# Hybrid decoder trunk on eight cores: early bias tables over x, value products in column halves, residual sums read from PSUM, paired FFN sums, two squares on TensorE

## The chip, the cores and the metric

The kernel runs on the eight cores of one Trainium2 chip, each with its own copy of the program and no exchange between them. The metric is the device time in microseconds of the slowest core. Engines are named as in the profile: PE is TensorE (PEld its weight loads), DVE VectorE, ACT ScalarE, POOL GpSimd, SP SyncE, which issues nearly all loads. SBUF is the memory on the chip that all engines share, PSUM holds what TensorE writes.

## The reference, cut to what matters

Sequence 1024, width 1024, two layers. Layer 0 mixes a gated spatial branch with sparse attention, layer 1 is a convolution module; each is followed by a SwiGLU FFN of 2816 hidden columns.

```python
def layer_norm(x, g, b, eps=1e-5):
    mu = jnp.mean(xf, axis=-1, keepdims=True)
    var = jnp.mean(jnp.square(xf - mu), axis=-1, keepdims=True)
    ...
# in nsa, for a block of 128 queries; 8 heads, 2 key/value heads, head width 64
    o_c = softmax(q kc + bias_c) vc          # 63 compressed blocks
    o_s = softmax(q ks + bias_s) vs          # selected blocks
    o_w = softmax(q kw + bias_w) vw          # window of 512
    o = g[..., 0:1] * o_c + g[..., 1:2] * o_s + g[..., 2:3] * o_w
def hybrid_mixer(x, ...):
    uv = jax.nn.gelu(h[..., :2 * A_WIDTH])
    a_out = spatial_gating(uv[..., :A_WIDTH], uv[..., A_WIDTH:], ln_g, ln_b, w_s, b_s)
    ...
    return jnp.concatenate([a_out, b_out], axis=-1) @ w_out
def swiglu(x, w_gate, w_up, w_down):
    return (jax.nn.silu(x @ w_gate) * (x @ w_up)) @ w_down
for layer in range(2):
    y = hybrid_mixer(x, ...) if layer == 0 else conv_module(x, ...)
    x = layer_norm(ALPHA * x + y, norm_mix_g[layer], norm_mix_b[layer])
    x = layer_norm(ALPHA * x + swiglu(x, ...), norm_ffn_g[layer], norm_ffn_b[layer])
```

(The three lines for o_c, o_s and o_w are shortened; bias is a table of 32 distance buckets by 8 heads.)

## The kernel before

Each core computes 128 of its own tokens, and in layer 0 the 32 before them too (the halo, for the convolution): TM is 128, TX is 160. For attention it computes keys and values of all 1024 positions up to its own tokens. Data lie with features on the 128 partitions and tokens along a row; KT is 8, the number of feature tiles.

**Weights as a stream.** Weights come in chunks of 128 x 1024 float32. SyncE loads a chunk into one of 4 raw buffers (9 once attention is over), as soon as the split of the chunk four places earlier is done. ScalarE casts it to w_hi (float32r), VectorE (GpSimd for a few) subtracts to get w_lo (bf16). A linear product then has two parts: w_hi times the activation's high and low part together (the second tile of the bank, columns t to 2t, gets the low part's), and w_lo times the activation in bf16. So a result is the sum of two pieces in one PSUM bank: ScalarE copies the second to the tile half (lo_copy), VectorE adds half and the first (total). Each engine runs a program of its own, written in order by hand, with semaphores between them; linear_ahead says how many chunks ScalarE and VectorE split by which step.

**The stretch ahead of attention.** The bias table goes to a scratch in DRAM, and is read back in a skewed form, one load of 512 KB in pieces of 512 bytes per head (nbias) and four smaller ones per halo unit (nbias_h). nbias lies over x_r, the copy of x that keys, values and the gating input (gv) read, so SyncE waits for gv_full before the first table. Its order is: chunks up to ("u", 0), table 0, chunks ("u", 1) to ("u", 3), the other tables, chunks of w_out. GpSimd adds a mask to each table's compressed part (nbias_c), and then masks ws_t and normalises v_gm, on which the spatial product of the gated branch waits.

**Attention.** There are ten units: for each key/value head four heads with 128 queries each, and a halo unit that holds 32 queries of the four heads. For a unit TensorE forms logits in PSUM; VectorE adds the bias and takes the minimum (`tensor_tensor_reduce`, signs are turned); ScalarE takes the exponent with its sum; VectorE scales by gate over sum; TensorE transposes the result in four groups of up to four tiles, ScalarE copies a group to probs_t, and TensorE multiplies each tile by the 64 value columns of the head. All 14 products of a unit add up in the same 64 partitions of one bank (`rows`), the lower half for an even head and the upper for an odd one. Then ScalarE copies the result to cat_r, VectorE subtracts and casts. values(u, n) of a unit stand in turn with transposes of the group two ahead, and logits of unit u + 2 stand behind values(u, 1). The spatial product stands inside logits(5) and logits(6).

**Projections behind it.** For w_out, down0, conv_out and down1 (outputs), each of the 8 output tiles m is added to the residual res, the tile is squared on ScalarE, and squares 0 to 6 are added on VectorE (square_sum); TensorE forms the mean over features with the matrix mean_w (norm_share per tile) and the mean square from the sum and the eighth square (norm_squares). The FFN forms per f a gate and an up tile: total, silu, product, then parts (h_r high and low, h_b) that down reads.

## Time and profile before

| | us |
|---|---|
| median of 3 runs | 609.17 (608.59 to 613.08) |
| profiled execution, its own time | 611.14 |
| its span on the slowest core (core 1), first to last instruction | 609.4 |
| TensorE busy, weight loads busy | 541.8, 473.1 |
| VectorE, ScalarE, GpSimd busy | 465.8, 372.7, 74.2 |
| loads from HBM | 108.26 MB |

The times below are microseconds from the start of the span of core 1. Columns of busy time in a stretch can hide that another engine sets the pace in its neighbour stretch, so they are to be read one stretch at a time. A row of instructions gives start, duration, engine, line, operation, output and inputs with their shapes, the count of instructions that are merged, and in brackets the idle time before it with what ended it. A float32 matmul shows as two records.

### The profile page before, as it was taken

What the parts mean: (1) busy time and instruction counts of PE and PEld (TensorE: products, weight loads), DVE (VectorE), ACT (ScalarE), POOL (GpSimd) and SP (SyncE); (2) the same over time, 40 slices, a digit from 0 to 9 for tenths busy, and PEclk for the clock granted to TensorE, in tenths of its full rate; (3) what the DMA queues carried; (4) which work ended last, traced back from release to release, by engine and by line L of the source; (5) the groups of instructions that cost most, each with busy time, mean ns of one, the idle gap of its engine ahead of it and who ended that gap; (6) DMA issues with size and microseconds to landing.
All of it is one profiled execution on the core that took longest, in us unless ns stands there. A gap on an engine that the chain in (4) does not pass through costs nothing.

```text
span 609.4 us, 11804 instructions; the slowest of 8 cores (596.4 to 609.4 us)
## 1 busy us (share of the span) xinstructions
PE 541.8 (89%) x4394; PEld 473.1 (78%) x4394; DVE 465.8 (76%) x1078; ACT 372.7 (61%) x771; POOL 74.2 (12%) x93
## 2 busy tenths in 40 slices
PE   5999999689799998999997998897788799997894
PEld 4557997567577786998896997797678698887893
DVE  2663405486776578899998698899997889999596
ACT  3452416386577466777686757723428688887673
POOL 5100001120612210344400000003000000000000
PEclk9899999799999997999998999999899699998898
DMA  7861412888400276589899596352440549999561
GB/s 216 271 223 33 144 34 52 182 166 166 163 2 1 104 237 213 166 259 286 261 284 305 170 309 243 105 162 82 139 139 36 174 144 314 329 335 317 200 197 35
DMA packets 39845, 109.63 MB, mean 180 GB/s; under 512 B 3667, under 2 KB 14803, under 8 KB 39619
## 3 DMA queue, kind: packets, MB, share of 16 engines
q1 hardware_dynamic: 39040, 106.41, 57.4%
q0 software_dynamic: 640, 2.09, 1.1%
q8 instruction: 35, 0.57, 0.4%
q10 hardware_dynamic: 108, 0.38, 0.3%
q14 instruction: 22, 0.18, 0.1%
HBM read 108.26 MB, written 0.60 MB: 179 GB/s over the span
## 4 chain that ended last, share of the span: by engine, by line
PE 36%; DVE 35%; issue 10%; ACT 7%; SPq 6%; DMA 3%; POOL 2%; ACTq 0%; DVEq 0%
DVE w_lo L392 12%; PE ps L614 9%; PE ps L522 5%; DVE sum_f L1226 4%; PE ps L621 4%; PE ps L548 4%; SPq L452 4%; PE ps L725 3%; DVE conv_y L1419 2%; SPq L455 2%; PE ps L530 2%; ACT w_hi L383 2%; DVE late_lo L392 2%; DVE conv_odd L1419 2%; PE ps L711 2%
## 5 line engine op out<-in xcount | busy, mean ns | idle before, releaser
L392 DVE TENSOR_TENSOR w_lo<-w_raw,w_hi 128x1024 bf16<-128x1024 f32 x78 | 94.5, 1230 | 27.7 <-ACT w_hi L383 27.5
L383 ACT CAST w_hi<-w_raw 128x1024 fp32r<-128x1024 f32 (+1 forms) x85 | 86.4, 1035 | 13.1 <-DMA w_raw<-in_weights 12.7
L392 DVE TENSOR_TENSOR w_lo<-late_raw,w_hi 128x1024 bf16<-128x1024 f32 x75 | 92.5, 1243 | 1.0 <-ACT w_hi L383 1.0
L614 PE MATMUL ps<-act_r,w_hi 128*128 128x320 f32 (+1 forms) x480 | 87.3, 323 | 6.4 <-DVE q_f L1228 5.5
L614 PEld LDWEIGHTS ps<-act_r,w_hi 128*128 128x128 f32 (+1 forms) x480 | 73.1, 192 | 7.1 <-DVE q_f L1228 5.7
L383 ACT CAST w_hi<-late_raw 128x1024 fp32r<-128x1024 f32 x75 | 77.2, 1040 | 0.0
L945 ACT COPY half<-ps 128x160 f32<-128x160 f32 (+2 forms) x133 | 36.0, 276 | 38.0 <-PE ps L621 38.0
L614 PE MATMUL ps<-h_r,w_hi 128*128 128x320 f32 (+1 forms) x304 | 51.2, 322 | 7.4 <-ACT w_hi L383 6.2
L614 PE MATMUL ps<-act_r_m,w_hi 128*128 128x256 f32 x352 | 53.9, 295 | 1.0 <-DVE act_r_m L1361 0.7
L614 PEld LDWEIGHTS ps<-h_r,w_hi 128*128 128x128 f32 x304 | 46.5, 211 | 9.0 <-ACT w_hi L383 7.7
L1585 POOL TENSOR_SCALAR_AFFINE_SELECT diag<-cols 128x512 f32<-128x512 f32 (+2 forms) x36 | 31.9, 919 | 163.9 <-PE ps L808 114.5
L621 PE MATMUL ps<-act_b,w_lo 128*128 128x160 bf16 (+1 forms) x480 | 43.0, 236 | 6.3 <-DVE w_lo L392 5.6
L614 PEld LDWEIGHTS ps<-act_r_m,w_hi 128*128 128x128 f32 x352 | 46.7, 195 | 1.5 <-issue 0.8
L621 PEld LDWEIGHTS ps<-act_b,w_lo 128*128 128x128 bf16 (+1 forms) x480 | 32.5, 99 | 13.7 <-DVE w_lo L392 9.4
L808 PE MATMUL ps<-conv_x,diag 128*128 128x128 f32 x242 | 31.5, 293 | 7.4 <-DVE conv_x L1446 4.3
L725 PE MATMUL ps<-probs_t,v_sel_win 128*64 128x128 f32 x256 | 36.0, 280 | 1.3 <-ACT probs_t L1051 0.7
L522 PE MATMUL ps<-x_r,w_hi 128*128 128x512 f32 (+1 forms) x128 | 33.4, 417 | 4.2 <-DVE x_r L389 2.7
L808 PEld LDWEIGHTS ps<-conv_x,diag 128*128 128x128 f32 x242 | 30.4, 208 | 8.2 <-issue 6.1
L522 PEld LDWEIGHTS ps<-x_r,w_hi 128*128 128x128 f32 x128 | 25.2, 205 | 13.5 <-DVE x_r L389 6.2
L1051 ACT COPY probs_t<-ps 128x512 f32<-128x512 f32 (+1 forms) x38 | 19.5, 516 | 24.2 <-PE ps L711 24.2
L725 PEld LDWEIGHTS ps<-probs_t,v_sel_win 128*64 128x64 f32 x256 | 26.9, 136 | 7.9 <-issue 6.4
L1152 ACT ACTIVATE silu_f<-sum_f 128x160 f32<-128x160 f32 (+1 forms) x44 | 14.2, 324 | 29.4 <-DVE sum_f L1226 29.2
(235 smaller groups left out, 1062.6 us busy)
## 6 DMA issues: line engine op xcount, KB each, us to landing
w_raw<-in_weights SPq DMA_DIRECT2D x94, 512.0 KB, 6.1
late_raw<-in_weights SPq DMA_DIRECT2D x88, 512.0 KB, 6.1
w_raw<-in_x_t SPq DMA_DIRECT2D x8, 512.0 KB, 6.1
nbias<-bias_scratch SPq DMA_DIRECT2D x8, 512.0 KB, 14.7
w<-in_w SPq DMA_DIRECT2D x1, 1024.0 KB, 9.2
nbias_h<-bias_scratch SPq DMA_DIRECT2D x8, 112.0 KB, 8.3
res<-in_x_own POOLq DMA_DIRECT2D x1, 640.0 KB, 7.9
gm_gb<-in_gmlp_gb POOLq DMA_DIRECT2D x1, 512.0 KB, 11.2
```

Of the source, the lines that this page charges most:

```text
L383: nc.scalar.copy(out, raw).then_inc(hi_done, 1)
L392: e.tensor_tensor(lo_part(c, 0, c.cols), raw, hi_part(c, 0, c.cols), ALU.subtract).then_inc(c.lo[0], 1)
L452: sp.dma_start(nbias[:, h], bass.AP(scratch, h * SEGS, [[1, P], [SEG, KT], [1, P]])).then_inc(nbias_in[u], 16)
L522: nc.tensor.matmul(ps[:, banks[h], 0:n], hi_part(c, k * P, (k + 1) * P), x_r[:, x, k, t0 + h * n:t0 + (h + 1) * n], start=(k == 0 and x == ...
L548: nc.tensor.matmul(out, x_r[:, x, k, t * P:(t + 1) * P], hi_part(c, *cut), start=(k == 0 and x == 0), stop=False)
L614: nc.tensor.matmul(ps[0:m, b, 0:2 * t], hi_part(c, o_, o_ + m), x(k)[0], start=(k == 0), stop=False)
L621: last = nc.tensor.matmul(ps[0:m, b, 0:t], lo_part(c, o_, o_ + m), x(k)[1], start=False, stop=(k == tiles - 1))
L725: last = nc.tensor.matmul(ps[rows, b, 0:P], v, probs_t[0:w, gi % 3, j * P:(j + 1) * P], start=(n == 0 and j == 0), stop=(n == 3 and j == l ...
L808: last = nc.tensor.matmul(taps_sum(c), diag[c][:, j, :], conv_x[:, c, CONV_W - 1 - j:CONV_W - 1 - j + TM], start=(j == 0), stop=(j == PE_T ...
L945: ins = nc.scalar.copy(out, src)
L1226: ins = nc.vector.tensor_tensor(out, src, other, ALU.add)
L1585: last = nc.gpsimd.affine_select(out=diag[c][:, at:at + n, :], in_=cols[:, t0:t0 + n].unsqueeze(2).broadcast_to([P, n, P]), compare_op=ALU ...
```

## The change

Five parts are joined.

1. The halo tables become slots 6 and 7 of nbias, whose layout is by key tile first, so that slots 0 to 5 of a key tile lie over the first 768 tokens of x's high part; the tables of heads 6 and 7 lie behind (nbias_late). SyncE issues tables 0 to 3 behind vt_full 6 and ahead of the gates and u chunks, the other tables behind ("u", 3). The square root for v_rstd moves from ahead of the q copies to unit 1, and GpSimd adds each compressed bias in two operations. VectorE folds the row mask into the gates once, and scales by two column scalars in one operation.
2. The products of a unit alternate between the two column halves. ScalarE copies the odd half out (o_odd), VectorE adds the even half (o_sum), and two heads share one copy to cat_r, one subtraction and one cast.
3. In outputs() VectorE reads both pieces from PSUM, and the convolution's bias joins the second addition. lo_copy is gone there.
4. In the FFN one ScalarE copy and one VectorE addition serve gate and up, and one set of parts serves two f.
5. Squares 6 and 7 go to TensorE, and only squares 0 to 5 are added up; the last share of the mean stands between them.

```diff
         loads(after(("kwin", 0)))
         sp.dma_start(w1[:], a["w1"]).then_inc(w1_in, 16)
-        loads(after(("u", 0)))
+        loads(after(("q", 3)))
         sp.wait_ge(bias_out, 16)
+        sp.wait_ge(vt_full, KT - 2)
+        for u in range(G):
+            bias_of(u)
+        loads(after(("u", 3)))
         sp.wait_ge(gv_full, 2)
-        bias_of(0)
-        loads(after(("u", 3)))
-        for u in range(1, len(UNITS)):
+        for u in range(G, len(UNITS)):
             bias_of(u)
...
             for j, (_, w, branch, t) in enumerate(tiles[n]):
...
-                last = nc.tensor.matmul(ps[rows, b, 0:P], v, probs_t[0:w, gi % 3, j * P:(j + 1) * P],
-                                        start=(n == 0 and j == 0), stop=(n == 3 and j == len(tiles[3]) - 1))
+                at = ahead + j
+                last = nc.tensor.matmul(ps[at % 2 * DH:(at % 2 + 1) * DH, b, 0:P], v, probs_t[0:w, gi % 3, j * P:(j + 1) * P],
+                                        start=(at < 2), stop=(at >= total - 2))
...
+            pe.wait_ge(ln_sqsum, (KT - 3) * (e + 1))
             nc.tensor.matmul(ps[:, 7, 0:t], mean_w[:], sq_sum[:, 0:t], start=True, stop=False)
+            pe.wait_ge(ln_sq, KT * e + KT - 1)
+            nc.tensor.matmul(ps[:, 7, 0:t], mean_w[:], square[:, KT - 2, 0:t], start=False, stop=False)
+            norm_share(e, KT - 1)
...
         def outs(u):
             act.wait_ge(pv_done, 4 * u + 4)
-            for src, rows, tiles, cut in out_parts(u):
-                nc.scalar.copy(cat_r[rows, tiles, 0, cut], src).then_inc(o_hi, 1)
+            if u >= 2:
+                act.wait_ge(o_sum_ok, out_sums(u - 1))
+            nc.scalar.copy(o_odd[:, u % 2, :], ps[DH:P, 6 + u % 2, 0:P]).then_inc(o_odd_ok, 1)
+
+        def out_hi(u):
+            if u not in OUT_GROUPS:
+                return
+            src, tiles, cut = out_parts(u)
+            act.wait_ge(o_sum_ok, out_sums(u + 1))
+            nc.scalar.copy(cat_r[:, tiles, 0, cut], src).then_inc(o_hi, 1)
...
+                if n == 2 and u == 1:
+                    act.wait_ge(gv_var, 2)
+                    act.wait_ge(const_ok, 4)
+                    nc.scalar.activation(v_rstd[:], v_mean[:, :, 1], ACT.Sqrt, bias=eps[:]).then_inc(gv_sd, 1)
...
+                nc.vector.tensor_scalar(part, part, inv[:, u % 2, j:j + 1], gate[:, of:of + 1], ALU.mult,
+                                        ALU.mult).then_inc(p_norm, 1)
...
-                other, got = half[:, s % 4, 0:t], ps[:, lin_bank[name, m], 0:t]
-                dve.wait_ge(lo_out, s + 1)
+                other, got = ps[:, lin_bank[name, m], t:2 * t], ps[:, lin_bank[name, m], 0:t]
+                dve.wait_ge(lin_full, s + 1)
...
+            def total_pair(f):
+                s, b = COPY[f"gate{layer}", f], lin_bank[f"gate{layer}", f]
+                dve.wait_ge(lo_out, s + 2)
+                nc.vector.tensor_tensor(sum_f[:, (2 * f) % 4:(2 * f) % 4 + 2, 0:t], ps[:, b:b + 2, 0:t],
+                                        half[:, half_at(s):half_at(s) + 2, 0:t], ALU.add).then_inc(sum_done, 2)
...
             for f in range(FT):
-                total((f"gate{layer}", f), sum_f[:, (2 * f) % 4, 0:t])
-                if f:
-                    product(f - 1)
+                total_pair(f)
                 upto(linear_ahead[STEP[f"gate{layer}", f]], dve)
-                total((f"up{layer}", f), sum_f[:, (2 * f + 1) % 4, 0:t])
-                if f >= 2:
+                product(f)
+                if f % 2 == 0 and f > 1:
                     parts(f - 2)
...
```

On SyncE, ahead of attention, before. in_weights rows are chunks (the one of 192 columns is the gates), nbias and nbias_h the tables of main and halo units:

```order
L459 DMA w1_61<-in_w1 128x2048
L436 DMA w_raw_49<-in_weights 128x1024 x10
L436 DMA w_raw_49<-in_weights 128x192
L436 DMA w_raw_49<-in_weights 128x1024
L452 DMA nbias_99<-bias_scratch 128x8x128
L436 DMA w_raw_49<-in_weights 128x1024 x3
L452 DMA nbias_99<-bias_scratch 128x8x128 x3
L455 DMA nbias_h_100<-bias_scratch 32x7x128 x4
L452 DMA nbias_99<-bias_scratch 128x8x128 x4
L455 DMA nbias_h_100<-bias_scratch 32x7x128 x4
```

The same place on SyncE in the changed kernel:

```order
L472 DMA w1_61<-in_w1 128x2048
L449 DMA w_raw_49<-in_weights 128x1024 x10
L465 DMA nbias_101<-bias_scratch 128x8x128 x4
L449 DMA w_raw_49<-in_weights 128x192
L449 DMA w_raw_49<-in_weights 128x1024 x4
L468 DMA nbias_101<-bias_scratch 32x7x128 x4
L465 DMA nbias_101<-bias_scratch 128x8x128 x2
L465 DMA nbias_late_102<-bias_scratch 128x8x128 x2
L468 DMA nbias_101<-bias_scratch 32x7x128 x4
```

Four tables moved ahead of the gates and u chunks, and no table stands between u chunks.

On VectorE, in the first FFN, two f before:

```order
L392 TENSOR_TENSOR w_lo<-late_raw,w_hi 128x1024 [waits hi_done]
L1226 TENSOR_TENSOR sum_f<-ps,half 128x160 [waits lo_out]
L1476 TENSOR_TENSOR h_f<-sum_f,silu_f 128x160 [waits h_lo,sum_done,silu_ok]
L392 TENSOR_TENSOR w_lo<-late_raw,w_hi 128x1024 [waits hi_done]
L1226 TENSOR_TENSOR sum_f<-ps,half 128x160 [waits lo_out]
L1467 TENSOR_TENSOR h_r<-h_f,h_r 128x160 [waits h_hi]
L1469 CAST h_b<-h_f 128x160
```

The same place in the changed kernel:

```order
L398 TENSOR_TENSOR w_lo<-late_raw,w_hi 128x1024 [waits hi_done]
L1532 TENSOR_TENSOR sum_f<-ps,half 128x320 [waits lo_out]
L398 TENSOR_TENSOR w_lo<-late_raw,w_hi 128x1024 [waits hi_done]
L1539 TENSOR_TENSOR h_f<-sum_f,silu_f 128x160 [waits h_lo,silu_ok]
L398 TENSOR_TENSOR late_lo<-late_raw,late_hi 128x1024 [waits hi_done]
L1532 TENSOR_TENSOR sum_f<-ps,half 128x320 [waits lo_out]
L398 TENSOR_TENSOR w_lo<-late_raw,w_hi 128x1024 [waits hi_done]
L1539 TENSOR_TENSOR h_f<-sum_f,silu_f 128x160 [waits h_lo,silu_ok]
L1526 TENSOR_TENSOR h_r<-h_f,h_r 128x2x160 [waits h_hi]
L1527 CAST h_b<-h_f 128x320
```

The first seven rows are one f, the ten rows are two: a sum of 320 columns replaces two of 160, and the subtraction and the cast come once in two f.

On TensorE, at the end of w_out's norm, before (products of res with mean_w are shares of the mean):

```order
L621 MATMUL ps<-cat_b,w_lo 128x160 x7
L763 MATMUL ps<-res,mean_w 128x160 [waits sum_done] x3
L772 MATMUL ps<-sq_sum,mean_w 128x160 [waits ln_sqsum,o_lo]
L774 MATMUL ps<-square,mean_w 128x160 [waits ln_sq]
L490 MATMUL ps<-ident_b 128x128 [waits ln_var]
```

The same place in the changed kernel:

```order
L636 MATMUL ps<-cat_b,w_lo 128x160 x7
L778 MATMUL ps<-res,mean_w 128x160 [waits sum_done] x2
L787 MATMUL ps<-sq_sum,mean_w 128x160 [waits ln_sqsum,o_sum_ok]
L789 MATMUL ps<-square,mean_w 128x160 [waits ln_sq]
L778 MATMUL ps<-res,mean_w 128x160 [waits sum_done]
L792 MATMUL ps<-square,mean_w 128x160 [waits ln_sq]
L505 MATMUL ps<-ident_b 128x128 [waits ln_var]
```

The last share of the mean moved behind the sum of squares and the seventh square.

## Rows read from the trace of the kernel before

**Rows 1.** Cores: span and mean granted TensorE clock

```profile
core 1: 609.4 us, clock 0.956
...
core 4: 596.4 us, clock 0.970
```

**Rows 2.** Windows of core 1: stretch, length, busy time (instructions), PEclk, DMA share, GB/s

```profile
62.00:100.00 38.00, 38.00 (x265) 33.89 (x263) 12.02 (x16) 13.88 (x23) 0.00 (x0) 1.00 0.23 70
...
181.01:188.62 7.61, 7.61 (x53) 5.71 (x52) 6.10 (x20) 5.46 (x14) 0.00 (x0) 1.00 0.00 0
188.62:196.23 7.61, 7.61 (x53) 5.71 (x52) 4.75 (x17) 5.68 (x15) 1.34 (x3) 1.00 0.01 2
237.00:330.00 93.00, 87.50 (x757) 80.91 (x757) 89.57 (x187) 70.55 (x151) 26.34 (x30) 0.97 0.81 247
...
510.00:555.00 45.00, 44.32 (x450) 39.94 (x450) 45.00 (x99) 38.20 (x85) 0.00 (x0) 1.00 1.00 331
```

The engines stand in the order PE, PEld, DVE, ACT, POOL.

**Rows 3.** ScalarE in order of time, ahead of the u products

```profile
114.53 1.04 ACT L383 CAST w_hi<-w_raw 128x1024 fp32r<-128x1024 f32 x1 [5.86 <-DMA w_raw<-in_weights]
```

**Rows 4.** TensorE in order of time: first u product, first logits

```profile
117.12 2.50 PE L614 MATMUL ps<-act_r,w_hi 128*128 128x320 f32 x8 [5.48 <-DVE q_f L1228]
...
127.65 0.70 PE L684 MATMUL ps<-ks,qs_m 128*128 128x512 f32 x2
```

**Rows 5.** SyncE's queue in order of time, issue times

```profile
102.03 0.38 SPq L452 DMA_DIRECT2D nbias<-bias_scratch  x1
104.80 3.93 SPq L436 DMA_DIRECT2D w_raw<-in_weights  x3
108.77 9.88 SPq L452 DMA_DIRECT2D nbias<-bias_scratch  x3
...
124.37 12.27 SPq L452 DMA_DIRECT2D nbias<-bias_scratch  x4
136.68 9.27 SPq L455 DMA_DIRECT2D nbias_h<-bias_scratch  x4
```

**Rows 6.** Chain of waits: start, duration, what

```profile
78.36 1.83 PE ps L548 x16
...
145.08 9.49 DMA nbias_h<-bias_scratch
...
165.45 0.46 PE ps L668 x2
```

**Rows 7.** TensorE of core 4: first logits, first spatial product

```profile
120.92 1.17 PE L684 MATMUL ps<-ks,qs_m 128*128 128x512 f32 x4
...
154.75 0.39 PE L668 MATMUL ps<-ws_t,v_gm 128*128 128x128 f32 x2
```

**Rows 8.** TensorE: one group of value products and what follows

```profile
182.89 1.09 PE L725 MATMUL ps<-probs_t,v_sel_win 128*64 128x128 f32 x8
183.91 0.66 PE L711 MATMUL ps<-ident,probs 128*128 128x128 f32 x4
```

**Rows 9.** Weight loads of the same group

```profile
182.89 0.85 PEld L725 LDWEIGHTS ps<-probs_t,v_sel_win 128*64 128x64 f32 x8 [0.22 <-issue]
```

**Rows 10.** VectorE in layer 1's FFN, one period

```profile
522.06 0.28 DVE L1226 TENSOR_TENSOR sum_f<-ps,half 128x128 f32<-128x128 f32 x1
522.26 0.28 DVE L1467 TENSOR_TENSOR h_r<-h_f,h_r 128x128 fp32r<-128x128 f32 x1
...
522.60 1.22 DVE L392 TENSOR_TENSOR w_lo<-w_raw,w_hi 128x1024 bf16<-128x1024 f32 x1
...
525.27 0.28 DVE L1226 TENSOR_TENSOR sum_f<-ps,half 128x128 f32<-128x128 f32 x1
```

**Rows 11.** TensorE in the same period: starts of two products

```profile
524.31 1.20 PE L614 MATMUL ps<-act_r_m,w_hi 128*128 128x256 f32 x8
...
525.84 1.20 PE L614 MATMUL ps<-act_r_m,w_hi 128*128 128x256 f32 x8
```

**Rows 12.** VectorE in the last norm: first sum, variance

```profile
599.33 0.29 DVE L1396 TENSOR_TENSOR res<-res,half 128x128 f32<-128x128 f32 x1 [1.32 <-ACT half L945]
...
601.48 0.29 DVE L1366 TENSOR_TENSOR rstd<-ps,rstd 128x128 f32<-128x128 f32 x1 [0.36 <-PE ps L774]
```

217 lines of the change are left out of this document (121 added, 96 removed).

## Prediction

> **What bounds the kernel now.** I read the cores first, then busy time by stretch, then the chain of waits, then each engine's instructions in order where the chain turns. The slowest core spans 609.4 us and the fastest 596.4 [rows 1]; both do the same work, so some of the span is waiting that a luckier core is spared.
>
> No engine bounds the whole program. In attention TensorE does: it is busy in all 7.61 us of a main unit while VectorE has 4.8 to 6.1 and ScalarE 5.5 to 5.7 [rows 2]. In both FFNs VectorE does: 89.6 of 93 us in layer 0 and 45.0 of 45 in the middle of layer 1, where TensorE is close behind with 44.3 and the DMA engines are busy all the time [rows 2].
>
> Ahead of attention, queues do. ScalarE waits 5.86 us for a weight chunk [rows 3]; it is the chunk of ("u", 1), queued at 104.8 [rows 5], with the first bias table, queued at 102.0, ahead of it. The first u product waits 5.48 us for it, and runs at the lower clock after that wait (2.50 us for eight matmuls) [rows 4]. The tables follow on SyncE from 108.8 to 145.95 [rows 5], the last halo table lands at 154.57, GpSimd needs 10.9 us more to add the compressed bias and normalise v_gm, and TensorE's spatial product waits for that until 165.45 [rows 6]. Core 4, spared most of it, starts its first logits at 120.9 and the spatial product at 154.75 [rows 7].
>
> **Early tables, and what they free.** SyncE now issues tables 0 to 3 behind vt_full 6. The seventh token tile starts at 78.4 [rows 6], so that is some 24 us before the old place, and from 62 to 100 us the DMA engines were busy 0.23 of the time [rows 2]. The chunk of ("u", 1) still has to wait for its raw buffer (queued at 104.8 as before), but nothing slow is ahead of it: I take 3 to 5 us to landing for the 9.7 that it had, so the u products start near 111 and not 117, at the full clock, and the first logits at 120 for 127.65 [rows 4, 7]. This alone is not the gain, for the spatial product waits for the last table. From the end of the u loads to the end of its tables SyncE took 37.2 us [rows 5]. Counted in 512-byte pieces that was 7x1024 + 8x224 = 8960; now 5888 are left, so 24.4 us, and the last issue ends near 133.2. By the issue times of the last four tables and halos it is 135 to 139 (12.3 for four tables, 9.3 for the last halo, 5 to 9 for the first one). Landing took 8.6 us behind the issue [rows 5, 6] and GpSimd 10.9: the spatial product is ready between 152.7 and 158, say 154.3, nearer the count of pieces, since the queue ahead is empty now. TensorE gets there at 120 + 33.8 (as on core 4) = 153.8, less what its units shrink, so GpSimd sets it. Gain: 165.45 - 154.3 = **11 us**, bounds 5 (tables behind other queue work) and 14 (all lands early and TensorE sets it). GpSimd's added operation per table and the square root with its two table loads in unit 1 (about 2.9 us of ScalarE) lie in the time that TensorE would wait anyway; without that cover they cost up to 3 us.
>
> **Value products in column halves.** Eight records (four fp32 products of 64 columns) take 1.02 us from 182.89 to 183.91, 0.128 us a record, 0.255 a tile [rows 8]; the eight weight loads take 0.85 us and lie under them, 0.106 each [rows 9]. Alternating halves lets neighbouring tiles run side by side if the array does that. No row shows two halves back to back, so both bounds are far: 0 if they still queue, half (0.128 us a tile) if they overlap fully, and a loss is not excluded (rival 3). I take overlap, since the rows show that loads already hide under products and only the shared columns keep the products apart. A unit has 14 tiles, so TensorE's own need falls from 7.6 to 5.8 us, and then ScalarE (5.7, plus 0.15 for the odd copy) and their mutual waits set it: I take 6.6. Behind the spatial product 6.5 units' worth of value groups remain: 6.5 x 1.0 = **6.5 us**, bounds 0 and 11.6 (91 tiles x 0.128).
>
> On this place the skill speaks twice. The Trainium skill, TensorEngine Tiling (Array Packing), Key Properties, says that different tiles can run weight loads and matmuls in parallel; by it alone the term would be 11.6. The Trainium skill, TensorE: Matmul & The Clock Gate, Part 3, says a weight load overlaps a matmul in flight only when its row group differs. The loads here share all rows with the product and still lie under it [rows 8, 9]; so by this trace that rule does not hold as worded.
>
> The output side: per unit one more 64-row copy on ScalarE and one sum on VectorE, against one cat copy, subtraction and cast for two heads together; VectorE also drops three dependent operations on one column, about 0.6 us a unit. Hidden under TensorE now, needed for the 6.6. At the end, copy, sum, copy, subtraction follow each other: +0.2 us.
>
> **Paired FFN operations.** A VectorE tensor_tensor of 1024 columns lasts 1.22 us and one of 128 lasts 0.28 [rows 10]: 1.05 ns a column, and of the 0.20 us between starts some 0.066 is fixed. Per f the change drops one sum and half of a subtraction and a cast: two such shares, 0.13 us, x 22 = 2.9 us in each layer. The order of waits stays good: silu(f) needs the pair's sum, a w_lo step of 1.2 us stands before product(f). Layer 0 is VectorE's to the end; with one pair of parts fewer behind the last product I take **3.2 us** (1 to 4). In layer 1 the period is 3.21 us (522.06 to 525.27) and TensorE's floor 2 x 1.53 = 3.06 [rows 10, 11], which leaves 0.15, so it fits; but the DMA engines are already busy throughout at 331 GB/s, and would have to give 4% more. I take **2.2 us** (0 to 3.3).
>
> **Residual sums from PSUM.** ScalarE's copy leaves the path where VectorE waits for it: at 599.33 it had waited for the copy, 0.3 us behind TensorE's last product [rows 12]. Four first sums and three last ones: 2.1 us gained. Elsewhere the copies are free.
>
> **Two squares on TensorE.** One addition (0.2 us) goes, but the last share of the mean now queues behind sq_sum and the seventh square: two more matmuls of 0.2 to 0.3 us each, up to 0.65 at the lower clock, before ScalarE copies the mean. In the last norm the mean comes some 0.5 us later, and rstd, at 601.48 now [rows 12], about 0.4 later than it would. Five norms, 0.3 to 0.8 each: 2.1 us lost. With the sums this is zero (2 us either way).
>
> **The sum.** 11 + 6.5 - 0.2 + 3.2 + 2.2 = 22.7 us. The profiled span 609.4 becomes 586.7. Its own time was 611.14, 1.7 over the span and 2.0 over the median 609.17 of the runs, so the forecast in terms of the median is **586.5 us**.
>
> **Rivals.**
> 1. The halves don't overlap: loads or the write into one bank keep the products in turn. For it: records never start closer than 0.128 us here. Against it: loads are shorter than that. Attention keeps 7.6 us a unit: 586.5 + 6.5 = 593.
> 2. The tables merely move the wait. Four tables, issued from 78 us on, delay the gates and first u chunk, or GpSimd ends near 160. Against it: 20 us of weak DMA load, and core 4. Then 5 us or less of the 11 is left: 586.5 + 6 to 8 = 594.
> 3. Slower: each change of half makes the next weight load wait for the product in flight, because both use the same rows and the spare weight buffer of the one half does not serve the other. That lays 0.106 us bare on each record, 0.21 a tile. 91 tiles: 19.3 us; units grow to 10.6 us, the three before the spatial product push TensorE to about 162.6, 8.3 behind GpSimd: 586.5 + 6.5 + 19.3 + 8.3 = 620.6. It ends above the old time from about 0.14 us a tile. Against it: loads lie under products of the same rows today [rows 8, 9]. The TensorE page's rule above would give this case.
> 4. Layer 1 of the FFN gains nothing since DMA is full, and ScalarE starts to wait for landings: +2.2 us, inside the range of the others.
>
> **How the numbers follow.** Forecast 0.57; rival 1 0.24; rival 2 0.10; rival 3 0.06; 0.03 for anything else. From the forecast, the low end takes the table term at 14 and the halves near their bound (3 + 5 = 8, and some of the FFN bounds): 577. The high end takes in rivals 1 and 2 with a few us of their own spread: 598. Left out are rival 3 and parts of the tails, under 0.2. A measurement here tells about 1% (6 us) from no change. The forecast and rivals 1 and 2 are faster by more: 0.90; rival 3 gives slower by over 1% in half of its span (0.14 to 0.21 us a tile): 0.03; the rest, 0.07, is within 1%.
>
> **What would show it.** In the profile after: the first logits near 120 and the spatial product near 154 with TensorE waiting for v_gm just before; value records 0.064 to 0.08 us apart within a group and units of 6.6 us (rival 1: 0.128 and 7.6; rival 3: over 0.2 and over 10); the w_lo steps of one f 3.08 us apart for a pair in layer 1; in every norm no ScalarE copy before the first sum, and the mean's copy some 0.5 us later. I would be wrong above all if an fp32 product does not share the array, or if ScalarE, with seven kinds of work in order, holds a unit at 7 us or more.

## The result, and the profile after

The changed kernel takes **599.68 us** (median of 4 runs, 598.95 to 602.31) beside 610.16 us for the kernel before on the same chip (4 runs): ratio **0.983, 95% interval 0.980 to 0.986**. That is 10.5 us faster. The forecast was 586.5 us, 577 to 598: the sign was right, the size was less than half. In some executions the cores of one die show a lower granted clock and the time is some per cent longer; all times and ratios below are of the other executions, but the traces of a_pool, a_nosq and best_nohalves are not.

The cores of the profiled execution, with their granted clocks:

```profile
core 1: 590.9 us, clock 0.961
...
core 4: 595.2 us, clock 0.967
...
core 7: 597.2 us, clock 0.972
```

Core 1, on which the forecast was worked out, lost 18.5 us of the forecast 22.7 [rows 1]. Core 4, which had been spared the late tables, lost 1.2. The slowest core of this execution is core 7, 12.2 below the slowest before. The sections below follow core 1 unless another is named.

**Ahead of attention.** ScalarE and TensorE in order of time, the rows that answer to [rows 3, 4]:

```profile
107.20 1.05 ACT L389 CAST w_hi<-w_raw 128x1024 fp32r<-128x1024 f32 x1 [1.83 <-DMA w_raw<-in_weights]
...
110.43 1.05 ACT L389 CAST w_hi<-w_raw 128x1024 fp32r<-128x1024 f32 x1 [1.98 <-DMA w_raw<-in_weights]
...
113.34 1.05 ACT L389 CAST w_hi<-w_raw 128x1024 fp32r<-128x1024 f32 x1 [1.65 <-DMA w_raw<-in_weights]
```

```profile
110.61 1.43 PE L629 MATMUL ps<-act_r,w_hi 128*128 128x320 f32 x8
...
122.21 2.04 PE L699 MATMUL ps<-ks,qs_m 128*128 128x512 f32 x4
```

The u products start at 110.6 and at full clock (1.43 us for eight), as forecast. Where ScalarE had waited 5.86 and 1.74 us for the chunks of ("u", 1) and ("u", 3), it now waits 1.83, 1.98 and 1.65 for the last three, and copies for the q sums stand behind each. The first logits come at 122.2, not 120, behind a wait of TensorE of 2.10 us, and they run at the lower clock (2.04 us for four records, 1.17 before).

**The spatial product.** GpSimd, then ScalarE, then VectorE, then TensorE of the same core, in order of time:

```profile
138.54 0.21 POOL L1613 TENSOR_TENSOR nbias_hc<-nbias,cmp_mask 128x7 f32<-128x7 f32 x1 [2.20 <-DMA nbias<-bias_scratch]
...
145.88 2.08 POOL L1624 TENSOR_SCALAR v_gm<-v_gm,v_mean,v_rstd 128x512 f32<-128x512 f32 x1 [6.28 <-DVE v_rstd L1370]
...
155.61 1.33 POOL L1626 TENSOR_TENSOR v_gm<-v_gm,gm_gb 128x512 f32<-128x512 f32 x1
```

```profile
139.28 1.28 ACT L1109 ACT_TABLE_LOAD   x1
140.57 0.30 ACT L1109 ACTIVATE v_rstd<-v_mean,eps 128x2 f32<-128x2 f32 x1
...
141.20 1.28 ACT L1067 ACT_TABLE_LOAD   x1
```

```profile
145.62 0.16 DVE L1370 RECIPROCAL v_rstd<-v_rstd 128x2 f32<-128x2 f32 x1
```

```profile
157.20 0.46 PE L683 MATMUL ps<-ws_t,v_gm 128*128 128x128 f32 x2 [2.39 <-DVE low L1311]
```

The last table reaches GpSimd at 138.5, some 16 us earlier than before and 5 earlier than forecast. But then GpSimd stands **6.28 us** for the reciprocal of the square root, which the change had moved into unit 1: ScalarE comes to it at 139.3, behind it loads the table for exp again, and VectorE takes the reciprocal at the end of that unit, at 145.6. TensorE waits 2.39 us. The row names VectorE's low, which had long been done; the wait ends 0.26 us behind GpSimd's last v_gm, so that is what it was for. Without its own wait GpSimd still took 12.1 us from the last table to the last v_gm, where the kernel before took 10.9 [rows 6]. The product comes at 157.2, not 154.3. All eight cores show this wait of 2.4 us.

**The units of attention.** One group of value products with its loads, which answers to [rows 8, 9]:

```profile
161.51 0.66 PE L740 MATMUL ps<-probs_t,v_sel_win 128*64 128x128 f32 x8
162.10 0.66 PE L726 MATMUL ps<-ident,probs 128*128 128x128 f32 x4
```

```profile
161.51 0.42 PEld L740 LDWEIGHTS ps<-probs_t,v_sel_win 128*64 128x64 f32 x8 [0.17 <-issue]
```

Eight records take 0.59 us where they took 1.02: 0.074 a record, inside the forecast 0.064 to 0.08. The halves run side by side, though 0.59 is more than half of 1.02. Four stretches of the core, in the columns of [rows 2]: an undisturbed unit, the unit with the square root, the unit behind the first halo unit, and the last two units with what follows them:

```profile
132.58:138.91 6.33, 6.33 (x53) 4.43 (x52) 4.02 (x12) 4.56 (x13) 0.87 (x4) 1.00 0.98 263
138.91:146.31 7.40, 6.39 (x53) 4.45 (x52) 4.53 (x14) 7.29 (x16) 1.12 (x3) 1.00 0.27 106
170.60:180.07 9.47, 7.89 (x53) 5.33 (x52) 7.98 (x22) 6.40 (x15) 1.74 (x2) 0.82 0.01 2
186.40:201.90 15.50, 13.53 (x131) 9.79 (x130) 10.45 (x23) 9.54 (x27) 5.75 (x3) 1.00 0.28 103
```

Where nothing waits a unit takes 6.33 us, less than the 6.6 forecast and filled by TensorE to the last hundredth. The other stretches are where the gain went. In the second, ScalarE is busy 7.29 of 7.40 us, 2.9 of it for the two table loads and the root. For the third, ScalarE, VectorE and TensorE in order of time:

```profile
173.20 0.24 ACT L1094 CAST cat_r<-o_sum 128x64 fp32r<-128x64 f32 x1 [2.67 <-DVE o_sum L1332]
```

```profile
170.73 1.47 DVE L1323 TENSOR_SCALAR probs<-probs,inv,gates_m 128x1024 f32<-128x1024 f32 x1
...
172.71 0.46 DVE L1332 TENSOR_TENSOR o_sum<-ps,o_odd 64x64 f32<-64x64 f32 x2
```

```profile
174.76 0.43 PE L740 MATMUL ps<-probs_t,v_sel_win 128*64 128x128 f32 x2 [1.04 <-ACT probs_t L1079]
```

ScalarE waits 2.67 us for the sum of the two halves, which VectorE takes only behind its scales. Behind that wait stand a weight split and the copies of probs_t, and TensorE waits for those; then its clock falls, to 0.82 in the mean of the stretch. Of the 3.1 us that this unit takes above 6.33, TensorE is idle for 1.6 and busy for 1.6 more. GpSimd has a share in the wait: while it works on mix_f, from 170.8 to 172.5, VectorE's scale takes 1.47 us (0.81 in the next unit) and its subtraction for cat_r 0.53 (0.28 elsewhere), both ahead of the sum.

In the fourth stretch VectorE and GpSimd do the same on every core; the rows of core 0:

```profile
191.19 4.16 DVE L1323 TENSOR_SCALAR probs<-probs,inv,gates_m 128x640 f32<-128x640 f32 x2
```

```profile
190.38 4.92 POOL L398 TENSOR_TENSOR w_lo<-w_raw,w_hi 128x1024 bf16<-128x1024 f32 x2
```

Two scales that take 0.84 us elsewhere last 4.16 while GpSimd splits two weight chunks. The slowest core, core 7, has one thing more. Its TensorE also waited 2.39 us ahead of the spatial product, and from there ran at the lower of its two levels (1.2 for 2.4 GHz):

```profile
158.51 0.77 PE L683 MATMUL ps<-ws_t,v_gm 128*128 128x128 f32 x2 [2.39 <-DVE low L1311]
```

```profile
158.00:162.00 4.00, 3.49 (x15) 2.88 (x17) 1.38 (x5) 0.00 (x0) 0.25 (x1) 0.50 0.00 0
162.00:166.00 4.00, 4.00 (x26) 2.67 (x28) 1.38 (x5) 1.12 (x3) 0.86 (x1) 0.65 0.00 0
```

From the spatial product to the last value product it took 48.0 us, core 1 took 44.7. Cores 2 and 4 are like it (47.1, 46.6), the other five like core 1, although all eight waited as long.

**FFN.** VectorE in layer 1, two periods, and VectorE's groups in layer 0 (busy time, mean ns), answering to [rows 10]:

```profile
505.00 0.42 DVE L1532 TENSOR_TENSOR sum_f<-ps,half 128x256 f32<-128x256 f32 x1
...
511.22 0.42 DVE L1532 TENSOR_TENSOR sum_f<-ps,half 128x256 f32<-128x256 f32 x1
```

```profile
L1532 DVE TENSOR_TENSOR sum_f<-ps,half 128x320 f32<-128x320 f32 x19 | 9.1, 481 | 0.0
...
L1526 DVE TENSOR_TENSOR h_r<-h_f,h_r 128x320 fp32r<-128x320 f32 x10 | 7.4, 742 | 0.0
```

Two steps of f take 6.22 us, 3.11 each where 3.21 were and 3.08 were forecast. In layer 0 the sum of 320 columns read from PSUM takes 481 ns, but the subtraction of the same size between SBUF tiles 742 in the mean: 0.91 us each while GpSimd works, 0.48 each when it does not. In layer 1, where GpSimd does nothing, sum and subtraction of 256 columns take 417 ns both.

**Last norm.** VectorE's first sum and variance, and ScalarE's copy of the mean [rows 12]:

```profile
580.59 0.29 DVE L1449 TENSOR_TENSOR res<-res,ps 128x128 f32<-128x128 f32 x1 [1.05 <-PE ps L636]
...
583.00 0.28 DVE L1419 TENSOR_TENSOR rstd<-ps,rstd 128x128 f32<-128x128 f32 x1
```

```profile
582.49 0.27 ACT L1134 COPY mean<-ps 128x128 f32<-128x128 f32 x1 [0.95 <-PE ps L778]
```

No copy stands ahead of the first sum. From that sum to the variance it is 2.41 us for 2.15 before.

### The profile page after: what moved, and what is told of

Same layout as the page of the kernel before. It is cut to its first block, busy times and chain, and to the rows that moved or that the text cites. A ratio compares the mean times of both kernels' runs of the same rounds, so it can differ in the third digit from the quotient of the medians.

```text
span 597.2 us, 11592 instructions; the slowest of 8 cores (588.9 to 597.2 us)
## 1 busy us (share of the span) xinstructions
PE 522.2 (87%) x4404; PEld 456.1 (76%) x4404; DVE 456.3 (76%) x957; ACT 362.8 (61%) x677; POOL 77.2 (13%) x103
## 4 chain that ended last, share of the span: by engine, by line
DVE 41%; PE 33%; issue 12%; ACT 10%; DMA 3%; SPq 0%; POOL 0%; ACTq 0%; DVEq 0%
DVE w_lo L398 16%; PE ps L629 8%; PE ps L537 5%; PE ps L563 4%; PE ps L636 4%; ACT w_hi L389 3%; DVE late_lo L398 3%; DVE conv_y L1477 2%; PE ps L545 2%; DVE conv_odd L1477 2%; PE ps L740 2%; DVE sum_f L1532 2%; DVE h_f L1539 2%; PE ps L726 2%; PE ps L569 2%
## 5 line engine op out<-in xcount | busy, mean ns | idle before, releaser
L389 ACT CAST w_hi<-w_raw 128x1024 fp32r<-128x1024 f32 (+1 forms) x85 | 86.5, 1036 | 18.2 <-PE ps L636 10.9
L398 DVE TENSOR_TENSOR w_lo<-late_raw,w_hi 128x1024 bf16<-128x1024 f32 x75 | 90.9, 1222 | 2.9 <-ACT w_hi L389 2.9
L629 PE MATMUL ps<-act_r,w_hi 128*128 128x320 f32 (+1 forms) x480 | 85.2, 318 | 2.9 <-DVE q_f L1272 2.0
L629 PEld LDWEIGHTS ps<-act_r,w_hi 128*128 128x128 f32 (+1 forms) x480 | 71.0, 187 | 3.7 <-DVE q_f L1272 2.4
L629 PE MATMUL ps<-h_r,w_hi 128*128 128x320 f32 (+1 forms) x304 | 49.3, 313 | 6.6 <-ACT w_hi L389 6.2
L629 PEld LDWEIGHTS ps<-h_r,w_hi 128*128 128x128 f32 x304 | 44.5, 201 | 8.2 <-ACT w_hi L389 7.6
L636 PEld LDWEIGHTS ps<-act_b,w_lo 128*128 128x128 bf16 (+1 forms) x480 | 32.0, 98 | 13.3 <-DVE w_lo L398 8.8
L825 PE MATMUL ps<-conv_x,diag 128*128 128x128 f32 x242 | 30.3, 286 | 8.7 <-DVE conv_x L1504 4.3
L825 PEld LDWEIGHTS ps<-conv_x,diag 128*128 128x128 f32 x242 | 29.2, 201 | 9.4 <-issue 7.4
L1198 ACT ACTIVATE silu_f<-sum_f 128x160 f32<-128x160 f32 (+1 forms) x44 | 14.3, 324 | 31.3 <-DVE sum_f L1532 29.6
L505 PE MATMUL ps<-ident_b 128*128 128x128 bf16 x272 | 22.1, 240 | 8.5 <-DVE rstd L1419 2.9
L726 PE MATMUL ps<-ident,probs 128*128 128x128 f32 (+1 forms) x138 | 24.7, 297 | 5.0 <-DVE probs L1323 5.0
L1129 ACT ACTIVATE square<-res 128x160 f32<-128x160 f32 (+1 forms) x32 | 10.4, 323 | 29.0 <-DVE res L1454 21.7
## 6 DMA issues: line engine op xcount, KB each, us to landing
nbias<-bias_scratch SPq DMA_DIRECT2D x6, 512.0 KB, 11.1
```

What stands on the lines that cost most here:

```text
L389: nc.scalar.copy(out, raw).then_inc(hi_done, 1)
L398: e.tensor_tensor(lo_part(c, 0, c.cols), raw, hi_part(c, 0, c.cols), ALU.subtract).then_inc(c.lo[0], 1)
L505: nc.tensor.matmul(ps[:, b, 0:P], ident_b[:], ident_b[:], start=True, stop=True)
L629: nc.tensor.matmul(ps[0:m, b, 0:2 * t], hi_part(c, o_, o_ + m), x(k)[0], start=(k == 0), stop=False)
L636: last = nc.tensor.matmul(ps[0:m, b, 0:t], lo_part(c, o_, o_ + m), x(k)[1], start=False, stop=(k == tiles - 1))
L726: last = nc.tensor.transpose(ps[0:w, b, j * P:(j + 1) * P], probs[:, u % 2, c0:c0 + w], ident[:])
```

## The experiments

A table of marks first; the runs below refer to it. "Last value" is the start of the last value product, a median over the eight cores. The units are those between successive logits, also medians: the undisturbed third, the one behind the first halo unit, and the tail from the last logits to the last value product.

| kernel | ratio to before (95%) | first logits | last value | 3rd unit | behind halo | tail |
|---|---|---|---|---|---|---|
| before | 1 | 127.2 | 213.8 | 7.6 | 7.6 | 16.9 |
| after | 0.983 (0.980 to 0.986) | 123.1 | 203.4 | 6.3 | 9.4 | 15.5 |
| b_tables | 0.986 (0.984 to 0.988) | 123.0 | 204.9 | 7.6 | 7.6 | 16.8 |
| b_halves | 1.008 (1.005 to 1.010) | 127.2 | 212.9 | 6.3 | 8.7 | 19.2 |
| a_nohalves | 0.987 (0.977 to 0.998) | 122.5 | 205.9 | 7.6 | 7.6 | 16.3 |
| a_sqrt2 | 0.977 (0.975 to 0.979) | 123.4 | 199.9 | 6.3 | 8.9 | 15.5 |
| s_pool | 0.980 (0.975 to 0.984) | 122.6 | 197.6 | 6.3 | 9.5 | 13.3 |
| s_hi | 0.968 (0.966 to 0.971) | 122.5 | 192.9 | 6.3 | 6.5 | 14.3 |
| a_all | 0.966 (0.961 to 0.970) | 124.1 | 192.8 | 6.3 | 6.5 | 13.3 |
| a_all_nosq | 0.958 (0.956 to 0.961) | 122.5 | 192.8 | 6.3 | 6.5 | 13.3 |
| best_nohalves | 0.984 (0.976 to 0.991) | 122.8 | 203.9 | 7.6 | 7.6 | 16.3 |

### Each part of the change alone

Four kernels are the kernel before with one part of the diff.

**b_tables**, the tables alone:

```diff
-        loads(after(("u", 0)))
+        loads(after(("q", 3)))
         sp.wait_ge(bias_out, 16)
+        sp.wait_ge(vt_full, KT - 2)
+        for u in range(G):
+            bias_of(u)
+        loads(after(("u", 3)))
...
```

> The kernel before with the early bias tables alone (tiles over x, new order of SyncE's queue); ScalarE's square root for the spatial gate stays where it was, ahead of the u products. Theory of the parts (each part gives about what was forecast, and the joined kernel loses it where the parts meet): first logits 5.5 us earlier, as in the joined kernel, GpSimd's spatial input ready some 11 us after its last bias table (about 151), so that TensorE itself sets the spatial product near 156 instead of 165.4: 9 us less, ratio 0.985. Rival (the tables themselves give little): the weight chunks for u still land late and the wait only moves, 5.5 us less or fewer, ratio 0.991 or above, with TensorE waiting for GpSimd at the spatial product.

Measured: 603.03 us, ratio 0.986, 8.6 us by the ratio. GpSimd's last v_gm, then TensorE, of core 1:

```profile
151.69 2.13 POOL L1583 TENSOR_TENSOR v_gm<-v_gm,gm_gb 128x512 f32<-128x512 f32 x1
```

```profile
157.42 1.18 PE L695 MATMUL ps<-ks,qs_m 128*128 128x512 f32 x4
158.44 0.39 PE L679 MATMUL ps<-ws_t,v_gm 128*128 128x128 f32 x2
```

GpSimd is done at 153.8, TensorE comes to the spatial product without a wait. The theory holds in the main and the rival falls; the first logits come 4.2 us earlier by the medians (5.5 expected), and GpSimd was expected to be done at 151. The part gives what TensorE's own units leave, and all eight cores now have nearly the same last value product (203.0 to 207.1).

**b_halves**, the value products alone:

```diff
...
-                last = nc.tensor.matmul(ps[rows, b, 0:P], v, ...
-                                        start=(n == 0 and j == 0), stop=...
+                last = nc.tensor.matmul(ps[at % 2 * DH:(at % 2 + 1) * DH, b, 0:P], v, ...
+                                        start=(at < 2), stop=(at >= total - 2))
...
```

> The kernel before with the value products in column halves and the paired outputs alone. The spatial product stays set by the last bias table (about 165.4), so only the units after it can gain: theory of the parts, 6 units by 1.3 us less, minus 2.5 to 3 us that ScalarE waits for the sum of the two halves in the unit of halo rows: 4 to 5 us less, ratio 0.993. Rival (ScalarE and VectorE set the unit as soon as TensorE is faster, so the halves are worth nothing by themselves): within 1 us, ratio 0.998 to 1.002.

Measured: 616.55 us, ratio 1.008: **slower**, where both theories had faster or equal. The units ahead of the spatial product take 6.3 us, and TensorE then waits there for the last table, as expected. Behind it nothing is won: 48.2 us to the last value product, 47.6 before. VectorE, GpSimd and TensorE of core 0, in the tail:

```profile
201.04 1.57 DVE L1299 TENSOR_TENSOR inv<-inv,gates_m 128x1 f32<-128x1 f32 x1
202.65 2.26 DVE L1302 SCALAR_TENSOR_TENSOR inv<-inv,cols,gates_m 128x1 f32<-128x1 f32 x1
```

```profile
200.24 4.65 POOL L394 TENSOR_TENSOR w_lo<-w_raw,w_hi 128x1024 bf16<-128x1024 f32 x2
```

```profile
205.64 1.08 PE L713 MATMUL ps<-ident,probs 128*128 128x128 f32 x4 [3.46 <-DVE probs L1309]
```

Two operations on a single column, 0.16 us each elsewhere, each end with one of GpSimd's two splits (the second ends at 204.91, the splits at 204.89). In the kernel before the same happens, and TensorE, slower then, waits only 0.56 us on that core. Here it waits 3.46 and drops to the lower clock behind it, so that the tail is 19.2 us for 16.9. That explains a gain of nothing; the further 0.8% is not in the profiled execution (its slowest core spans 609.0, 609.4 before). In the twelve runs the slowest core has a mean granted clock of 0.936 in the median, 0.956 in the kernel before beside it. That fits more time at the lower clock behind such waits, but no trace of those runs shows where, and the cause stays open.

**b_ffn** and **b_res**, the paired FFN sums and the residual sums alone:

```diff
-                total((f"gate{layer}", f), sum_f[:, (2 * f) % 4, 0:t])
+                total_pair(f)
...
```

```diff
-                lo_copy((name, m), bias=...)
+                other, got = ps[:, lin_bank[name, m], t:2 * t], ps[:, lin_bank[name, m], 0:t]
...
```

> The kernel before with the paired gate and up sums of both FFN layers alone. Theory of the parts: 3.1 us less in layer 0 and 1.1 us less in layer 1, as the marks of core 1 show in the joined kernel: 4.2 us less, ratio 0.993. The forecast's own terms say 5.4 us, ratio 0.991. Rival (the gain in the joined kernel comes from weights that are further ahead, not from pairing): under 1.5 us, ratio 0.998 or above.

Measured: 608.83 us, ratio 0.995 (0.993 to 0.997), 3.1 us. From the first to the last silu layer 0 takes 75.4 us for 76.5, layer 1 65.0 for 66.5. Some of it is lost again. From the last silu of the convolution block to layer 1's first it is 0.5 us more, 0.1 of that behind layer 1's first product. And from layer 0's last silu to the end of its norm, at the reciprocal, seven cores take 45.5 us and one 44.2, where six took 44.3 in the kernel before and two 45.8: TensorE waits 1.78 us for a weight chunk there, and in the longer cases runs at the lower clock behind it. The forecast of 5.4 falls.

> The kernel before with the residual sums read from PSUM alone (no ScalarE copy ahead of them; the bias of the second convolution product is added by VectorE). Forecast's term: 2.1 us less, 0.4 for each of the five norms, ratio 0.9965. Rival: the copies lay beside other work and VectorE's wait for the product itself stays, within 0.5 us, ratio 0.999 to 1.001.

Measured: 609.15 us, ratio 0.996 (0.994 to 0.999), 2.3 us by the ratio, with an interval of 0.6 to 3.9: the forecast term (2.1) holds within it.

The four ratios multiplied come to 0.985. The changed kernel has 0.983, although it also carries two things that none of the four has and that cost time: the late square root (3.9 us, a_sqrt2 below) and the squares on TensorE (some 2). So nothing was lost by joining. The halves, worth nothing alone, give 2.5 us at the last value product once the tables come early (a_nohalves below).

### The changed kernel with one thing undone

a_nohalves, a_pool, a_nosq and a_sqrt stand on two to four runs each, so that their intervals are about 1% wide either way; what they tell is in the traces.

**a_nohalves**: value products and outputs as before.

```diff
-                last = nc.tensor.matmul(ps[at % 2 * DH:(at % 2 + 1) * DH, b, 0:P], v, ...
+                last = nc.tensor.matmul(ps[rows, b, 0:P], v, ...
...
```

> The changed kernel with the value products and the outputs as they were before (one product after the other into the same 64 rows, each head's output copied and split alone); all else of the change stays. Theory (the column halves are worth what the traces of the joined kernel show, 6.33 us a unit against 7.61 where nothing waits, less what new waits take back): about 3 us slower than the changed kernel, 602.5 us. Rival (the halves give nothing, as they did alone, where the kernel came out slower; the joined kernel lives from tables, FFN pairs and residual sums): 597 to 600 us, no slower than the changed kernel.

Measured: 600.70 us (3 runs), ratio 0.987 (0.977 to 0.998). The time decides nothing. The last value product comes 2.5 us later than in the changed kernel: the halves give that much there, and no more.

**a_pool**: the low parts of three w_out chunks move from GpSimd to VectorE.

```diff
-            on_pool = weights < 2 or 12 <= weights < early and weights % 3 == 2
+            on_pool = weights < 2 or 12 <= weights < WEIGHTS.index(("w_out", 0)) and weights % 3 == 2
```

> The changed kernel with the low parts of three w_out chunks split by VectorE, not by GpSimd. In the changed kernel VectorE's two scales of 640 and 64 columns take 4.16 us for 0.84 while GpSimd splits two of these chunks (4.9 us), on every core. Theory (GpSimd's splits hold VectorE up, and TensorE waits behind it): the 4.16 becomes 0.84, less up to 3 times 1.23 us that VectorE splits now, part of it hidden: 1 to 3 us less than the changed kernel, 597.5 us. Rival (the stretch is bound elsewhere, or VectorE's own splits cost as much): within 0.7 us of the changed kernel, or slower.

Measured: 596.38 us (2 runs), ratio 0.978 (0.968 to 0.988); the time decides nothing here either. The tail shrinks from 15.5 to 13.3 us on the median core.

**a_nosq**: the squares summed on VectorE.

```diff
-            pe.wait_ge(ln_sq, KT * e + KT - 1)
-            nc.tensor.matmul(ps[:, 7, 0:t], mean_w[:], square[:, KT - 2, 0:t], start=False, stop=False)
-            norm_share(e, KT - 1)
...
```

> The changed kernel with the squares of the norms summed on VectorE as before (no second square and no late share of the mean on TensorE). Forecast's term: the squares on TensorE cost 0.3 to 0.8 us in each of five norms, so this kernel is 2.1 us faster than the changed one, 597.6 us. Rival: VectorE's sum of the seventh square was on the path as well, so that taking it to TensorE gains what the late mean costs or more: 600 to 602 us.

Measured: 602.67 us (3 runs), ratio 0.987 (0.979 to 0.995), nothing decided; a_all and a_all_nosq below are the better pair for it.

**a_sqrt** and, repeated on a second chip beside the changed kernel (**a_again**), **a_sqrt2**: the square root back to its old place, and its reciprocal ahead of the first scales.

```diff
         upto(after(("u", 0)), act)
+        act.wait_ge(gv_var, 2)
+        act.wait_ge(const_ok, 4)
+        nc.scalar.activation(v_rstd[:], v_mean[:, :, 1], ACT.Sqrt, bias=eps[:]).then_inc(gv_sd, 1)
...
```

> The changed kernel with the square root for the spatial gate back ahead of the u products (as before) and its reciprocal ahead of the first scales. In the changed kernel GpSimd stands 6.3 us for this reciprocal after its last table, TensorE waits 2.39 us for GpSimd at the spatial product, and ScalarE loads two tables inside the second unit. Theory (the moved square root lost part of the tables' gain): GpSimd's input is ready some 6 us earlier, the 2.39 us wait and about 1 us of the unit with the table loads go, and no half clock follows the wait: 3 to 4 us less than the changed kernel, 596 us. Rival (the table load of 1.28 us ahead of the u products delays the q sums as much, or ScalarE and VectorE set these units anyway): 599 to 601 us.

> The changed kernel itself once more, so that the three others stand beside it on one chip. Expected: ratio to the kernel before 0.983, within 0.980 to 0.986.

> The changed kernel with the square root for the spatial gate back ahead of the u products, once more, beside the changed kernel on one chip. In the first traces the last value product came at 198.9 us in the mean of the eight cores instead of 203.2. Theory (the moved square root lost part of the tables' gain): 3 to 4.5 us less than the changed kernel, ratio to before 0.976 to 0.978. Rival (the slowest core, which sets the time, falls to half clock after another wait, and nothing arrives at the end): within 1 us of the changed kernel.

Measured: a_sqrt 596.90 us (4 runs), 0.981 (0.972 to 0.989). On the second chip a_again 600.67 us, ratio 0.981 (0.979 to 0.984), and a_sqrt2 596.80 us, 0.977 (0.975 to 0.979): **3.9 us** faster than the changed kernel. GpSimd and TensorE of core 1 in a_sqrt2:

```profile
139.34 0.64 POOL L1616 TENSOR_SCALAR_AFFINE_SELECT ws_t<-ws_t 128x512 f32<-128x512 f32 x1
139.97 2.08 POOL L1622 TENSOR_SCALAR v_gm<-v_gm,v_mean,v_rstd 128x512 f32<-128x512 f32 x1
```

```profile
153.56 0.38 PE L683 MATMUL ps<-ws_t,v_gm 128*128 128x128 f32 x2
```

GpSimd goes on without a wait and is done at 150.7. TensorE does not wait at the spatial product, and the unit with the table loads is back at 6.3 us. From the first logits to the spatial product it is 31.6 us in the median of the cores, 34.6 in the changed kernel. The theory holds. The product stands at 153.6 on core 1 (156.2 in the median), near the forecast 154.3, but not as forecast: TensorE sets it and not GpSimd.

**a_chunk**: SyncE holds the tables behind the u chunks back until ScalarE has split the last of these.

```diff
         sp.wait_ge(gv_full, 2)
+        sp.wait_ge(hi_done, after(("u", 3)))
```

> The changed kernel, but SyncE issues the tables behind the u chunks only when ScalarE has split the last of them. Theory (the tables issued right behind share the DMA engines with the u chunks and so keep ScalarE waiting 1.8, 2.0 and 1.7 us for them on core 1): the three chunks land 2 to 4 us earlier, ScalarE's waits there go, first logits at 120 to 121 us instead of 122 to 124. The later tables come some 5 us later, the last at about 145, still ahead of the reciprocal that GpSimd waits for; the whole kernel 0 to 2 us less. Rival (the chunks wait for their own buffers and rate, not for the tables): first logits stay at 122 to 124 us and the kernel is no faster, or slower by what the tables lose.

Measured: 600.05 us, ratio 0.981 (0.979 to 0.984), the same as a_again; first logits at 122.8 in the median for 123.4. ScalarE of core 1, where the next table is not issued before 114.2:

```profile
107.28 1.05 ACT L389 CAST w_hi<-w_raw 128x1024 fp32r<-128x1024 f32 x1 [1.72 <-DMA w_raw<-in_weights]
...
111.79 1.05 ACT L389 CAST w_hi<-w_raw 128x1024 fp32r<-128x1024 f32 x1 [3.26 <-DMA w_raw<-in_weights]
...
113.08 1.05 ACT L389 CAST w_hi<-w_raw 128x1024 fp32r<-128x1024 f32 x1
```

The theory holds for one chunk of three. On seven of eight cores ScalarE no longer waits for the third chunk (0.03 us at most; 0.8 to 2.3 in a_again), on core 0 it waits 0.65, and the split of that chunk starts 1.5 us earlier in the median. The waits for the first (1.7 to 3.4 us) and, on six cores, for the second (1.3 to 3.3) stay with nothing behind the chunks in the queue. Of the 1.5 us 0.6 reaches the first logits, and nothing the end. Why the second takes some 6 us to land on one core and less on another stays open; no run of the changed kernel is without the tables that stand ahead of the chunks in the queue.

### What the halves are worth when nothing stands in their way

**a_all_nosq** has four edits on the changed kernel: square root early, w_out's low parts on VectorE, squares on VectorE, and ScalarE's high part of the outputs one step later:

```diff
-                if n == 2 and u:
+                if n == 3 and u:
                     out_hi(u - 1)
```

> The changed kernel with four edits: square root back ahead of the u products; w_out's low parts all on VectorE; ScalarE's high part of the outputs one step later (after the fourth transpose copy of the unit, where the sum of the halves is older); squares of the norms summed on VectorE. Theory (each edit takes away a wait that the change laid bare): 4.3 us for the square root, 2.2 us for the splits, about 1.5 us for ScalarE's wait for the sum, 1 us for the squares: 9 us less than the changed kernel, 590.5 us, ratio to before 0.968. Rival (these waits cover one another): 3 to 5 us less, no more than the square root alone.

Measured: **585.44 us**, ratio **0.958 (0.956 to 0.961)**: 15.2 us less than the changed kernel beside it, 26 less than before. It is the fastest of all, and the gain is more than the sum of the terms I gave (9); neither theory nor rival had it. The next four take it apart: s_pool and s_hi have the square root's diff and one more each (w_out's splits, the high part one step later), a_all has both, and best_nohalves is a_all_nosq with the diff of a_nohalves on it.

> The changed kernel with two of the four edits: square root back ahead of the u products, and w_out's low parts all on VectorE. The square root alone gave ratio 0.977 to before, all four edits 0.958. Theory (GpSimd's splits hold VectorE's scales up for 3.3 us and TensorE behind them): 2 to 3.5 us less than with the square root alone, ratio 0.972. Rival (the splits on VectorE lengthen the units they fall into by as much): ratio 0.976 to 0.978.

> The changed kernel with two of the four edits: square root back ahead of the u products, and ScalarE's high part of the outputs one step later. Theory (ScalarE's wait for the sum of the halves, 2.7 us in the unit after the halo unit, makes TensorE wait and lengthens that unit from 6.3 to 9.4 us): 3 to 5 us less than with the square root alone, ratio 0.970. Rival (that unit is long because VectorE is late, and ScalarE then waits one step later): ratio 0.976 to 0.978, and the unit still 9.4 us.

> The changed kernel with three of the four edits (square root, splits, high part), the squares left on TensorE. All four gave ratio 0.958. Theory (each norm pays 0.3 to 0.5 us for the late share of the mean): 1 to 2 us slower than all four, ratio 0.961. Rival (squares on TensorE cost nothing): 0.957 to 0.959.

> The kernel with all four edits, but with the value products and outputs as in the kernel before (square root early, splits on VectorE, squares on VectorE, each head's output copied and split alone). It prices the column halves where their new waits are taken away. Theory (1.3 us in each of ten units): 9 to 13 us slower than with all four edits, ratio 0.976. Rival (they give no more there than the 2.6 us earlier last value product in the changed kernel): 3 us slower, ratio 0.963.

Measured: s_pool 597.48 us (4 runs), 0.980 (0.975 to 0.984); s_hi 590.42 us (3 runs), 0.968 (0.966 to 0.971); a_all 587.73 us (6 runs), 0.966 (0.961 to 0.970); best_nohalves 599.70 us (2 runs, 596.30 and 603.10), 0.984 (0.976 to 0.991). Core 1, the unit behind the halo unit and the tail; first s_hi:

```profile
168.75:175.25 6.50, 6.37 (x54) 4.43 (x52) 6.22 (x18) 5.77 (x15) 0.63 (x2) 1.00 0.01 3
...
181.57:195.90 14.33, 13.51 (x131) 9.81 (x130) 10.34 (x23) 9.42 (x27) 5.77 (x3) 1.00 0.31 111
```

then a_all_nosq:

```profile
180.29:193.60 13.31, 13.31 (x132) 9.85 (x130) 7.23 (x23) 9.25 (x27) 0.88 (x1) 1.00 0.01 2
```

and the same work without halves, in best_nohalves:

```profile
172.50:180.11 7.61, 7.61 (x54) 5.71 (x52) 5.74 (x18) 5.46 (x14) 0.00 (x0) 1.00 0.24 69
187.72:204.00 16.28, 16.28 (x132) 12.82 (x130) 6.26 (x21) 8.47 (x23) 0.80 (x1) 1.00 0.00 1
```

The line moved by one step is the largest edit: beside the square root alone it takes the ratio from 0.977 to 0.968, the last value product from 199.9 to 192.9 and the unit from 8.9 to 6.5 us. Its theory holds and its rival falls. The splits bring the tail from 14.3 to 13.3 once that is done, from 15.5 to 13.3 alone; in time s_pool shows nothing (0.980 beside 0.977, where its theory had 0.972; the intervals overlap, and two of its cores ran at a clock of 0.90 and 0.91). Leaving the squares on TensorE costs 2.3 us between the medians of a_all and a_all_nosq and 4.5 by their ratios (from separate sets of runs, the intervals almost touching). a_all itself, at 0.966, is slower than its theory (0.961) and its rival had it. In the traces the way to four of the norms is 0.25 to 0.33 us longer and to the fifth some 0.5, 1.7 in sum, for the 2.1 forecast. And without the halves the repaired kernel has its last value product 11.1 us later and its ratio 0.025 higher, 15 us by the ratios, with an interval of about 5 us either way. The median core's span says 11.7 (592.5 for 580.8). So the halves are worth some 11 us, within the 9 to 13 of the theory, and in the changed kernel 2.5 of it arrived.

## Why the prediction was wrong, by its own steps

**Early tables, 11 us.** The u products (111; 110.6) and their full clock came as said. The first logits missed by 2 us (120; 122.2, median 123.1): I let one chunk land sooner and did not follow the two behind it, each of which holds up a copy for a q sum on ScalarE. SyncE's queue ended sooner than forecast (its last table issue at 128.4, not 133 to 139) and GpSimd's last table came at 138.5. What failed is the sentence that the added table work "and the square root with its two table loads in unit 1 ... lie in the time that TensorE would wait anyway". I priced the root by ScalarE's 2.9 us and not by when its result is asked for: GpSimd stood 6.28 us for the reciprocal, which VectorE takes at the end of that unit. That cost 3.9 us by a_sqrt2. Without it the spatial product is at 153.6 on this core. The term is 8.6 us by b_tables, for the whole kernel. Core 1 has more (8.2 even with the late root), core 4 less than nothing (154.75 before [rows 7], 157.8 after), and the metric is the slowest core. I had worked on one of five cores whose spatial product came at 165 to 169; on cores 3, 4 and 7 it came at 157.6, 154.7 and 161.5, and they had less to win.

**Value products in column halves, 6.5 us.** This is the step that was wrong. The overlap was right (0.074 us a record), and rivals 1 and 3 are out. The floor was 6.33 us a unit, not 5.8, since three groups of four tiles save 0.43 us each and the last group, a full tile beside the compressed one, saves nothing; 3 times 0.43 is 1.29, and 7.61 less 1.29 is 6.32. Wrong was "ScalarE (5.7, plus 0.15 for the odd copy) and their mutual waits set it: I take 6.6". Where nothing waits TensorE's own 6.33 us set the unit. Elsewhere two waits do, each in one or two units only: ScalarE's for the sum of the halves (the unit of 9.4 us, 2.9 above the 6.5 it takes in s_hi), and VectorE's for GpSimd's splits (15.5 us of tail for 13.3). The lower clock behind such waits adds to them. I had seen the output side as 0.15 us of ScalarE and 0.2 us at the end, not as a new order: copy by ScalarE, sum by VectorE behind its scales, and ScalarE waiting again with the copies of probs_t behind it. I had written that I would be wrong above all if ScalarE "holds a unit at 7 us or more"; it does so in two, once by table loads (7.4) and once by waiting (9.4). The term of 6.5 was for the way from the spatial product to the last value product: that takes 47.6 us before, 44.7 in the changed kernel and 39.0 where the waits are gone. At the last value product the halves are worth nothing alone, 2.5 us in the joined kernel, and 11 without the waits.

The Trainium skill, SBUF — State Buffer, Who interferes with whom, says that VectorE in its two-port modes, or with two inputs in SBUF against a GpSimd instruction that reads SBUF, shares a port pair with GpSimd as an exclusive lock held for the whole instruction. The traces agree. The two single-column operations of b_halves last 1.57 and 2.26 us and end with one GpSimd split each. In the changed kernel's layer 0 subtractions between SBUF tiles take 0.91 us while GpSimd works and 0.48 when it does not; sums with one input in PSUM take 0.48 either way.

**Paired FFN, 3.2 and 2.2 us.** Both terms were too large: by the marks 1.1 us, and 1.5 less 0.5 for the later first silu; by the ratio 3.1 together. What faster FFN steps gain is lost again in part where TensorE waits for a weight chunk at layer 0's down products: 1.3 us where the lower clock follows, on seven cores of b_ffn and on two of the kernel before. In layer 1 the period fell as said (3.11), but not over the whole layer, with the DMA engines busy throughout (1.00, 328 GB/s from 494 to 539). In layer 0 only 1.1 us of the saving shows in time. GpSimd builds the diagonals for the convolution for a good part of the layer and the longer paired operations between SBUF tiles wait behind it; that this is the cause was not tested.

**Residual sums, 2.1 gained; squares, 2.1 lost.** The first holds (b_res). The second is 1.7 us by the traces of a_all and a_all_nosq and 2.3 by their medians, on weaker evidence.

**The sum.** Core 1 gained 18.5 us of 22.7: 11.2 up to the last value product, for 17.5 forecast there, and 7.3 behind it, for 5.2. The 7.3 is luck: the median core gained 4.5 there, and core 1 of the kernel before had lost 1.5 us ahead of the FFN norm of layer 0 and 2.0 ahead of the last norm that its cores 2 and 5 had not. The time gained 10.5. The step that failed here is "the profiled span 609.4 becomes 586.7": I let core 1 stand for the slowest. Core 7 now takes 6.3 us more than core 1, 1.3 up to the spatial product, 3.3 in the units behind it, where the same wait is followed by the lower clock, and 1.7 behind the last value product. Rival 2 (594, "GpSimd ends near 160") came nearest to the time, and its place was right (157), but not its cause.

## What to carry to other kernels

When an engine gets faster, list what the others do in order, not how busy they are: each wait with something queued behind it is a candidate, and one line moved by one step was worth more here than the paired FFN or the residual sums. Price an operation that is moved by when its result is asked for. Where cores differ in what they wait for, work out the change on the luckiest core as well: core 4 won 1.2 us where core 1 won 18.5.

## What the runs showed of the hardware

Two fp32 products of 64 columns each, with all 128 rows and alternate column halves as target, run side by side: 1.02 us for eight records became 0.59, with the weight loads (0.42 us) still under them. The last pair of tiles, of which one is the compressed tile of 64 rows, gained nothing (0.36 us from one to the next, as before).

A single-column VectorE operation can last 2.26 us instead of 0.16 when GpSimd is splitting weights. What GpSimd does in a stretch is then a price on VectorE, and so on whoever waits for it: 0.56 us of TensorE's time in the kernel before, 3.46 in b_halves.

The same wait need not cost the same. All eight cores waited 2.4 us ahead of the spatial product; three ran at the lower clock behind it and took 46.6 to 48.0 us to the last value product, five did not and took 44.7.
